# The chunked recurrence of a decoder layer: two triangular inverses in flight, half-column levels, scans one slot later

## What was changed

The inverse of one iteration now spans two slots. In a slot, `stages(slot)` gives four iterations: `nx = slot + 1` is prepared, `a = slot` does levels 4 and 8, `b = slot - 1` levels 16, 32 and the last with H, `f = slot - 2` its outer products, transition and addition. The scan of `f` runs in the slot after. The loop goes from -1 to ITS + 2 instead of -1 to ITS. Levels 4 to 32 compute only the 32 of 64 columns that they change. Level 64 is no longer merged into W: its off-diagonal block `X64` is copied out, and H is made as `X64 (W Bt)` by two products. Adding the unit diagonal goes from VectorE to GpSimd. Buffers are doubled or tripled.

```diff
+    def stages(slot):
+        return [it if 0 <= it < ITS else None for it in (slot + 1, slot, slot - 1, slot - 2)]
+
+    SLOTS = range(-1, ITS + 3)
+    NORM_AT = ITS + 1                     # was ITS - 1
...
@@ GpSimd
+                wait("l_out", nx)
+                pool.tensor_tensor(Ws[nx % 3], Ws[nx % 3], IDENT8, ALU.add).then_inc(sem("w1"), 1)
@@ VectorE
             def crossing(it, n):
                 wait(f"p_x{n}", it)
-                dve.tensor_tensor(by_side(X), sides(1), mask(f"l_{n}"), ALU.mult)...
+                x = chain(n)
+                dve.tensor_tensor(Xs[x]..., LEVEL_OUT[x]...,
+                                  cst(A, f"x_{n}")....to_broadcast([P, 4, 2, C // 2]), ALU.mult)...
             def merge(it, n):
-                W = by_side(Ws[it % 2])
                 wait(f"p_z{n}", it)
-                add(W, W, sides(1), f"z{n}")
+                left = Ws[it % 3].rearrange("p (m s) (q two c) -> p m s q two c", s=2, two=2, c=n // 2)[:, :, :, :, 0, :]
+                add(left, left, LEVEL_OUT[chain(n)]..., f"z{n}")
@@ TensorE
+            def left_product(it, n, done):
+                W, N = Ws[it % 3], Ns[it % 3]
+                for m in range(4):
+                    for a, b in CORNERS:
+                        out = LEVEL_OUT[chain(n)][rows(b), a, m].rearrange("p (q c) -> p q c", c=n // 2)
+                        last_ = pe.matmul(out, N[rows(a), 2 * m + b], left_halves(W[rows(a), 2 * m + b], n), ...)
+                last_.then_inc(sem(done), 1)
...
+            def last_level(it):
+                wait("z32", it)
+                left_product(it, 64, "p_x64")
+                wait("b_out", it)
+                wait("x64", it)
...
+                crossed(OUTER, W, Bts[it % 2], "p_y")
+
+            def outer_inverse(it):
+                wait("x64", it)
+                wait("y", it)
...
+                crossed(OUTER, X64, Yw, "p_h")
...
+            for slot in SLOTS:
+                nx, a, b, f = stages(slot)
+                moving = slot - 2
+                if a is not None: merge_in(a, 4)
+                if f is not None: outer_keys(f)
+                if b is not None: merge_in(b, 16)
+                if f is not None: transition(f)
+                if a is not None: merge_out(a, 4)
+                if b is not None: merge_out(b, 16)
+                if f is not None:
+                    if own(f): own_outer_keys(f)
+                    addition(f)
+                    if own(f): reading(f)
+                if a is not None: merge_in(a, 8)
+                scan(moving, 0)
...
+                if b is not None: merge_in(b, 32)
+                if nx is not None: next_n(nx)
+                scan(moving, 1)
+                if a is not None: merge_out(a, 8)
+                scan(moving, 2)
+                if b is not None: merge_out(b, 32)
+                if nx is not None: next_lm(nx)
+                scan(moving, 3)
+                if nx is not None: turn(..., eight(V8, nx), "t_v"); turn(..., Kc, "t_k")
...
+                scan(moving, 4)
+                if b is not None: last_level(b)
+                scan(moving, 5)
+                if nx is not None: turn(..., AR[:, 0], "t_a"); turn(..., Bc, "t_b")
+                scan(moving, 6)
+                if nx is not None and own(nx): next_own(nx)
+                if b is not None: outer_inverse(b)
+                scan(moving, 7)
```

More of the change, by code:

```diff
@@ L1105, in rwkv_chunks @@
     rbk = NV.at(512, 8, C)
[L1106 to L1110, removed]
+    S, HR, YR = (rbk[:, 2 * n:2 * n + 2, :] for n in range(3))
+    rbs = temp()
+    RBs, RKs = ([rbs[:, 4 * x + 2 * y:4 * x + 2 * y + 2, :] for y in range(2)] for x in range(2))
+    xs = temp()
+    Xs = [xs[:, 4 * x:4 * x + 4, :].rearrange("p a (b n) -> p (a b) n", n=C // 2) for x in range(2)]
+    Ts = [temp(), temp()]
+    H, Yw, X64 = (temp() for _ in range(3))
+    dg = [RJ.first[:, x, 512:768].rearrange("p (a b) -> p a b", b=C) for x in range(4)]
+    third = temp()
+    DGs = [dg[0:2], dg[2:4], [third[:, 0:4], third[:, 4:8]]]
+    Ws, Ns = ([temp(), temp(), temp()] for _ in range(2))
+    Ats, Vts = ([temp(), temp(), temp(late)] for _ in range(2))
+    Bts = [temp(), temp()]
+    Ms, Kts = ([temp(), temp(late), temp(late)] for _ in range(2))
     OWN_M = 3
@@ L1191, in wait @@
             def wait(name, it):
-                if it >= 0:
+                if it is not None and it >= 0:
                     eng.wait_ge(sem(name), it + 1)
             def own_wait(name, it):
-                if it >= 0 and own(it):
+                if it is not None and it >= 0 and own(it):
                     eng.wait_ge(sem(name), it // 2 + 1)
@@ L1224, in turned, with rates @@
                 wait(f"p_t{n}", it)
-                copy(T_, whole(0), f"t{n}")
-            def rates(it, *ns):
-                for n in ns if it < 0 else ():
+                copy(Ts[chain(n)], whole(0), f"t{n}")
+            def rates(*ns):
+                for n in ns:
                     for x, (dst, bank_) in enumerate(zip((D8, A8), RATE_BANKS(n))):
@@ L1236, in _ @@
             wait("half_bias", 0)
[L1237 to L1243, removed]
+            for slot in SLOTS:
+                nx, a, b, f = stages(slot)
+                front = slot < 0
+                if front:
+                    rates(0, 1)
+                if a is not None:
+                    turned(a, 4)
+                if nx is not None:
@@ L1251, in _ @@
-                    own_wait("rh", it)
+                        wait(n, nx - 1)
+                    own_wait("rh", nx - 1)
                     act.activation(E1, LW, ACT.Exp).then_inc(sem("e1"), 1)
-                if now:
-                    turned(it, 8)
-                if more:
                     wait("lwx", nx)
                     act.activation(E0, E0, ACT.Exp).then_inc(sem("e0"), 1)
[L1258 to L1267, removed]
+                if f is not None:
+                    wait("p_q", f)
+                    copy(by_side(eight(A8, f)), sides(6), "qq")
+                if a is not None:
+                    turned(a, 8)
+                if slot == NORM_AT:
                     wait("norm", CENTRED)
@@ L1269, in _ @@
                     act.activation(SQ, NORM, ACT.Square).then_inc(sem("norm"), 1)
[L1270 to L1273, removed]
+                if b is not None:
+                    turned(b, 32)
+                if front:
+                    rates(2, 3)
+                if nx is not None:
+                    wait("p_n", nx)
+                    copy(by_side(Ns[nx % 3]), sides(6), "nr")
+                    if front:
+                        rates(4)
@@ L1274, in _ @@
                     wait("t_v", nx)
-                    copy(Vts[nx % 2], whole(V_BANK), "v_out")
+                    copy(Vts[nx % 3], whole(TURN_BANKS(nx)[0]), "v_out")
                     wait("t_k", nx)
[L1277 to L1281, removed]
+                    copy(Kts[nx % 3], whole(TURN_BANKS(nx)[1]), "k_out")
+                if front:
+                    rates(5)
@@ new lines, in _ @@
+                if b is not None:
+                    wait("p_x64", b)
+                    for x in range(2):
+                        r = slice(64 * x + 32, 64 * x + 64)
+                        last_ = act.activation(by_side(X64)[r, :, :, 0:C // 2], LEVEL_OUT[1][r], ACT.Copy)
+                    last_.then_inc(sem("x64"), 1)
+                    wait("p_y", b)
+                    copy(by_side(Yw), OUTER, "y")
+                    if own(b):
+                        copy(YR, OWN_OUTER, "yr")
@@ L1290, in _ @@
+                if front:
+                    rates(7)
+                if slot == NORM_AT:
                     wait("norm", VAR_)
                     act.activation(ROOT, VAR, ACT.Sqrt, scale=1.0 / HD, bias=cst(A, "gneps")).then_inc(sem("norm"), 1)
[L1292 to L1297, removed]
+                if b is not None:
+                    wait("p_h", b)
+                    copy(by_side(H), OUTER, "h")
+                    if own(b):
+                        copy(HR, OWN_OUTER, "hr")
@@ L1460, in _ @@
             dve.tensor_scalar(RJ[:, 13, OWN_COLS], RJ[:, 13, OWN_COLS], 0.5, 0.5, ALU.mult, ALU.add)
[L1461 to L1466, removed]
-                    running_decay(nx)
[L1468 to L1475, removed]
-                    keys(nx)
[L1477 to L1489, removed]
+            for slot in SLOTS:
+                nx, a, b, f = stages(slot)
+                front = slot < 0
+                moving = slot - 2
+                if front:
+                    removal(0)
+                if a is not None:
+                    crossing(a, 4)
+                if nx is not None:
+                    running_decay(nx)
+                if b is not None:
+                    crossing(b, 16)
+                if f is not None:
+                    keys_out(f)
+                    transition(f)
+                if a is not None:
+                    merge(a, 4)
```

(183 more changed lines are left out.)

301 lines of the change are left out of this document (158 added, 143 removed).

## What the kernel has to compute

```python
def rwkv7_time_mix(p, ...):
    ...
    def step(state, inp):
        r_t, w_t, k_t, v_t, kk_t, a_t = inp
        sa = jnp.einsum('bhvk,bhk->bhv', state, -kk_t)
        state = (state * w_t[:, :, None, :] + sa[..., None] * (kk_t * a_t)[:, :, None, :]
                 + v_t[..., None] * k_t[:, :, None, :])
        return state, jnp.einsum('bhvk,bhk->bhv', state, r_t)
    ...
    _, y = lax.scan(step, state0, (...))      # 8 heads of 64, 1024 tokens
    mean = jnp.mean(y, axis=-1, keepdims=True)
    var = jnp.mean(jnp.square(y - mean), axis=-1, keepdims=True)
    y = ((y - mean) * lax.rsqrt(var + GN_EPS)).reshape(B, S, RWKV_DIM) * ln_w + ln_b
    ...
```

## The kernel as it stood

| | |
|---|---|
| time, median of 3 (lowest to highest) | 750.45 us (750.12 to 752.84) |
| span of the profiled execution's slowest core | 749.0 us |
| its cores, first to last | 736.4 to 749.0 us |
| granted TensorE clock, die 0 / die 1 | 0.915 / 0.912 |
| PE / PEld busy | 633.3 us (85%) / 513.2 us (69%) |
| DVE / ACT / POOL busy | 443.9 (59%) / 291.3 (39%) / 122.9 us (16%) |
| L1582 (64 x 64 product groups), PE | 71.9 us in x2560, idle before 24.2 us |
| L1588 (transpositions), PE | 40.6 us in x224 |

### One profiled run, no edit

One profiled execution on the slowest core, in us unless ns is written; L12 is line 12 of the kernel. 1 busy time (PEld: TensorE's weight loads), 2 busy tenths in 40 slices (PEclk: granted clock), 3 DMA queues, 4 the chain that ended last, 5 costly groups with the idle time before them and its releaser, 6 DMA issues. The chain is left out here.

```text
span 749.0 us, 16336 instructions; the slowest of 8 cores (736.4 to 749.0 us)
## 1 busy us (share of the span) xinstructions
PE 633.3 (85%) x7072; PEld 513.2 (69%) x7072; DVE 443.9 (59%) x671; ACT 291.3 (39%) x429; POOL 122.9 (16%) x99
## 2 busy tenths in 40 slices
PE   3999999997987979998578777778777858899997
PEld 2788788887965646777247666667666746678885
DVE  3751449374276524663765555556454459799995
ACT  5702111111175633332353322233322225587873
POOL 0112122142000210020532432332330000000000
PEclk9999999999999889998678879789888668999999
DMA  8321110124374800000030001002011029889970
GB/s 243 138 84 41 46 56 29 57 59 154 130 242 155 265 0 1 1 1 1 1 113 31 3 24 66 3 7 83 3 32 59 3 71 320 282 270 331 338 283 28
DMA packets 22534, 75.91 MB, mean 101 GB/s; under 512 B 2624, under 2 KB 3520, under 8 KB 22080
## 3 DMA queue, kind: packets, MB, share of 16 engines
q1 hardware_dynamic: 22320, 74.84, 30.2%
q10 hardware_dynamic: 144, 0.04, 0.0%
HBM read 73.31 MB, written 0.52 MB: 99 GB/s over the span
## 5 line engine op out<-in xcount | busy, mean ns | idle before, releaser
L329 PE MATMUL psum<-u,split 128*128 128x512 f32 (+1 forms) x248 | 93.5, 377 | 14.7 <-DVE u L384 11.6
L560 DVE TENSOR_TENSOR last_split<-kept,last_split 128x1024 fp32r<-128x1024 f32 x80 | 93.3, 1218 | 4.3 <-ACT last_split L555 4.3
L330 PE MATMUL psum<-u,split 128*128 128x512 f32 (+1 forms) x248 | 92.3, 372 | 0.0
L1582 PE MATMUL psum<-attn_tiles 64*64 64x64 f32 x2560 | 71.9, 255 | 24.2 <-DVE attn_tiles L1344 11.2
L331 PE MATMUL psum<-u,split 128*128 128x512 f32 (+1 forms) x248 | 92.2, 372 | 0.0
L1221 ACT ACTIVATE attn_tiles<-psum 128x512 f32<-128x512 f32 (+1 forms) x60 | 34.1, 576 | 134.8 <-PE psum L1588 101.6
L1582 PEld LDWEIGHTS psum<-attn_tiles 64*64 64x64 f32 x2560 | 60.5, 163 | 29.9 <-issue 14.1
L555 ACT ACTIVATE last_split<-kept 128x1024 fp32r<-128x1024 f32 x80 | 78.4, 1052 | 0.0
L329 PEld LDWEIGHTS psum<-u,split 128*128 128x128 f32 x248 | 47.3, 191 | 25.1 <-DVE u L384 12.3
L275 ACT ACTIVATE split<-raw 128x1024 fp32r<-128x1024 f32 x16 | 17.0, 1060 | 117.6 <-PE psum L331 111.2
L568 PE MATMUL psum<-last_split,own_split 128*128 128x512 f32 x144 | 58.3, 405 | 5.1 <-DVE own_split L2031 2.2
(11 more groups left out here) (288 smaller groups left out, 1231.0 us busy)
## 6 DMA issues: line engine op xcount, KB each, us to landing
kept<-w_last SPq DMA_DIRECT2D x80, 512.0 KB, 6.2
raw<-w_first SPq DMA_DIRECT2D x16, 512.0 KB, 3.4
raw<-w_own SPq DMA_DIRECT2D x12, 512.0 KB, 5.9
tiles_rk<-x SPq DMA_DIRECT2D x8, 512.0 KB, 12.3
attn_tiles<-w_own SPq DMA_DIRECT2D x6, 512.0 KB, 6.3
kept<-w SPq DMA_DIRECT2D x2, 1024.0 KB, 7.1
attn_tiles<-w_tok SPq DMA_DIRECT2D x1, 1120.0 KB, 8.3
tiles_rk<-w_own SPq DMA_DIRECT2D x2, 512.0 KB, 6.0
```

Of the source, the lines that this page charges most:

```text
L329: pe.matmul(out, W[:, s, 0, c, :], hi_of(U)[:, c, cols], start=c == 0, stop=False)
L330: pe.matmul(out, W[:, s, 0, c, :], lo_of(U)[:, c, cols], start=False, stop=False)
L560: dve.tensor_tensor(self.W[s][:, 1], self.raw[self.raw_slot(u)[0]], self.W[s][:, 0].bitcast(F32), ALU.subtract).then_inc(self.split[s], 1)
L1582: last_ = pe.matmul(out[rows(b), a, m], lhs[rows(a), 2 * m + b], rhs[rows(a), 2 * m + b], start=True, stop=True)
```

## Forecast, written ahead of the run

The prediction took the inverse's serial chain to bound the recurrence before, TensorE's work after. First slot 14.5, seven slots 136.5, drain 15 + 28 us make 194 against 227 us; 750.5 - 34 gives 716 us, range 702 to 730.

## On the chip

Run time went down by 3.3%.

The changed kernel takes 726.95 us (724.31 to 728.34, 5 runs) against 751.24 us before (5 runs): ratio 0.9665, 95% interval 0.9635 to 0.9696, or 24.3 us less. The prediction was 716 us, in a range of 702 to 730.

The account below looks back on a forecast made before the run.

Parts of the forecast that it names:

- One chain of five serial levels set the period before: Recurrence: the inverse's five levels in series, 3.65 us each, set the 25.9 us iteration, not TensorE's or VectorE's work.
- eight equal iterations: Recurrence before the change: 227 us taken as eight equal iterations and a drain, one iteration 25.9 us.
- With two chains TensorE's work sets the slot: Full slots: the chain no longer sets the period; TensorE's work does, 20.3 us at a clock of 0.78.
- Half columns and one transposition less: Full slots: one transposition fewer and nine product groups with half the columns, worth 1 to 2 us per iteration.
- The first slot takes 14.5 us: Start of the recurrence: the first slot, without a second chain, takes 14.5 us.
- Seven full slots of 19.5 us, 136.5 us: Middle of the recurrence: seven slots with two chains, 19.5 us each including waits, 136.5 us in all.
- the forecast of the waits: Full slots: 1.5 to 2 us of waits left within the 19.5 us estimated for each.
- The drain, 15 + 28 us: Recurrence's end: last chain alone 15 us; outer products, two scans and normalisation of three pairs 28 us, against 12.6 us now.
- The output stage keeps its time: Behind the recurrence: the output stage is the same and keeps its time.
- The way to slower, a slot that stays at 25.9 us: In-order queue with two chains' waits keeps slots at 25.9 us: 239 us, so 762 us; slower by over 0.5% chance 0.04.

## Looking back

### Why the prediction was right on direction and too large in size

The main cause of the gain is the overlap of two inverse chains. Two chains with all 64 columns took 725.3 us, as fast as the change as a whole (726.95 us); the half-column levels on a single chain took 741.2 us, of 751 us before. The half columns are worth 10 us alone and nothing that could be measured beside the overlap. The smaller parts of the change (the last level without its merge, the diagonal on GpSimd, the later scans) stayed in that two-chain kernel and were not tried alone.

- **One chain of five serial levels set the period before.** Right. Steps of VectorE that were 0.27 us shorter gave the single chain 10 of at most 11 us, and gave nothing with two chains in flight. A second test says less: with 32 idle products of 3.9 us added per iteration, iterations 2 to 4 got 1.3 us shorter, but waits took in only 2.1 us of the products, and the granted clock rose from 0.81 to 1.00. In iteration 5, at a clock of 0.75 on one core, the same products made it up to 9 us longer. The period before was not the "eight equal iterations" of 25.9 us that the forecast used, either: on that core they took 24.7 to 29.5 us.
- **With two chains TensorE's work sets the slot.** Right in the main. The same products made three slots of the changed kernel 1.7 us longer each. TensorE still idles just under 4 us in a full slot.
- **Half columns and one transposition less are worth 1 to 2 us of TensorE's work per slot.** Wrong for the columns. A 32-column group of 32 records takes 0.67 us, a 64-column one 0.69 us. What the halving shortens is VectorE's work (0.69 to 0.42 us per operation), 13.5 to 11.6 us in a slot, and VectorE no longer stands on the path.
- **The first slot takes 14.5 us.** It took 14.8 us.
- **Seven full slots of 19.5 us, 136.5 us.** This is the term that was mis-sized: they took 146.3 us, 20.9 us each. The forecast gave a slot 17.5 to 18 us of TensorE's work at a clock of 0.85 and 1.5 to 2 us of waits. The work took 17 us, at a mean clock of 0.90; the idle time was just under 4 us. The slots at 0.85 took 23 us. Before the change TensorE idled 6.3 us per iteration.
- **The forecast has no term for stalls in the midst of product groups,** where TensorE waits for no semaphore: 0.9 to 2.9 us each on the profiled core, up to 3.7 us on others. They are most likely what the forecast of the waits was short by. Counted in TensorE's stream of instructions they stand 256 apart or a multiple of it, on every core, and each ends 2.2 to 3.2 us after the start of a 16 KB packet of its instructions. With 64 matmuls and their loads put ahead of the first slot they again ended at such places in the stream, and so at other places in the program, two of them 63 and 64 loads earlier. So TensorE waited for its instructions there. With weight loads held back the longest one fell from 2.89 to 1.52 us on the profiled core, and its slot from 23.4 to 21.4 us. Gaps of over 0.25 us in TensorE's loads that end at such places sum to 12.8 to 17.2 us per core in the seven slots (median 15.0), and to 4.4 to 7.7 us (median 4.9) in the seven iterations before. These 10 us more are as much as the seven slots overran; no run took the stalls away, so how much of the time would come back is open. After four of the seven stalls of 0.89 us and more on the profiled core the granted clock fell to half within 2.3 us; after the other three, one of 2.14 us among them, it did not.
- **The drain, 15 + 28 us.** It took 39.9 us, 3 us less than I gave it. The normalisation of three pairs now stands between the last two scans. In the timeline of the changed kernel (L1577 its reciprocal, L1610 a scan step) it holds TensorE for 3.7 us:

```profile
572.16 2.54 DVE L1577 RECIPROCAL tiles_rk<-tiles_rk 128x384 f32<-128x384 f32 x1
...
576.59 0.48 PE L1610 MATMUL psum<-attn_tiles,kept 64*64 64x64 f32 x4 [3.72 <-DVE attn_tiles L1442]
```

- **The output stage keeps its time.** Right. From the last state step to the end the median of the cores was 138.7 us and is 138.6 us; the 2.0 us more of the profiled core come from comparing two different cores.
- **The way to slower, a slot that stays at 25.9 us.** It did not come: no full slot on any core took over 24.3 us, and on the profiled core no wait of TensorE for a semaphore in them was longer than 1.1 us.

The recurrence was forecast to fall from 227 to 194 us and fell to 201 us: 9.8 us more in the full slots and 0.3 us in the first, 3.1 us less in the drain. The other 3 us of the shortfall lie outside it: the profiled execution of the changed kernel was 2.6 us faster than the median of its five. That the total lay within the stated range owes something to luck, as a drain guessed 3.1 us too long made up for a part of the full slots. With the drain right the forecast would have been 713 us, 14 us below the measured time, which is half the width of the range.

### What to carry to other kernels

When a chain of short dependent steps sets the period and the engine in its middle looks 75 to 80% busy, a second independent chain can be worth far more than shorter steps: here 26 us against 10. After that, shorter steps off the busiest engine's queue brought nothing here, so don't add the two gains. Count the price of a pipeline in its ramps: seven slots won 44 us and the first one 10, the drain gave 27 back. And leave room for waits that no semaphore explains: here a slot took 19.4 us at full clock with a stall of 0.9 us, and 23 us at a clock of 0.85 with stalls of 1.5 and 2.9 us. To find out what such a stall hangs on, count the engine's instructions up to it.

### What the runs showed of the hardware

- Work that does nothing can shorten a stretch, or lengthen it: 32 idle products in a 2.1 us wait went with a granted clock of 1.00 in place of 0.81 and took 1.3 us off each of three iterations, although they are themselves 3.9 us long. In iteration 5 a stall of 2.3 us came ahead of them, they took 7.1 us, and the iteration 34 us where it had been 25.0 us.
- TensorE stalled for 0.9 to 3.7 us inside groups with no semaphore, once in most dense slots, at nearly the same places on the cores and always a multiple of 256 instructions apart in its stream. The page of the changed kernel has

```profile
q8 instruction: 57, 0.93, 0.5%
```

  which is 16 KB in each packet. Each stall ended 2.2 to 3.2 us after one of them began. The Trainium skill, "Runtime: NRT & Kernel Launch", "Instruction fetch mechanics", says that an engine's instructions are fetched in blocks of 16 KiB, 256 of them, and that crossing a block's end is mostly hidden. The packet size and the 256 agree. In this dense stretch many crossings weren't hidden: the gaps at them add up to a median of 15.0 us per core in seven slots.
- A 64 x 64 product with 32 moving columns costs TensorE the same as one with 64 (0.67 and 0.69 us per group of 32 records). The weight loads beside them take 0.56 to 0.59 us in either case, so it is probably these that fill the time; that was not tried.
